# Sparse top-k search: the small bracket steps between two counts on GpSimd instead of VectorE, with a semaphore each way

## The chip, the cores and the metric

The kernel runs on one core of a Trainium2 chip. TensorE (PE in the rows) multiplies, VectorE (DVE) and ScalarE (ACT) do elementwise work and row sums, GpSimd (POOL) does small or irregular work, SyncE (SP) issues DMAs. The metric is the device time of one execution, in microseconds; lower is better.

## The reference: what is computed

One inference step of a one-layer decoder with three parallel head groups: windowed dilated attention (A), sparse attention (B) and cross-attention (C). The change touches B for the 4096-token prompt alone. For each query a scorer gives every earlier key a score, the 256 best keys are kept, and softmax attention runs over those:

```
dots  = einsum('nthd,nsd->ntsh', qi, ki) * IDX_DIM ** -0.5
score = einsum('ntsh,nth->nts', relu(dots), wi) * IDX_HEADS ** -0.5
score = where(arange(L) <= pos_q, score, -inf)
_, sel = top_k(score, 256)
...
p = softmax(q . k[sel] * HEAD_DIM ** -0.5, masked where sel > pos_q)
out = p . v[sel]
```

## The kernel before

Six stages run one after the other: memory projection, token projection, window and cross attention, **sparse attention** (`attend_sparse`), the sampled tokens, output projection. Barriers stand between them.

In the sparse stage the prompt is 32 tiles of 128 queries (t = 0 to 31); a tile of index t sees L = 128(t+1) keys, so a row of scores has 384 to 4096 columns. Three streams are woven into one fixed order, written out in "slots": a slot is one head n of one tile (6 heads each) and one chunk g of 512 keys.

- *Attention of tile t*: TensorE makes scores into one of four PSUM banks `SC`, VectorE adds the bias and finds the row minimum (`biased`, L1152 and L1158), ScalarE takes the exponential (L1067), TensorE turns it (L1025), ScalarE copies it out (L1075), TensorE multiplies with the values (L1035). `inverse` (L1164, L1169) makes one over the row sum on VectorE.
- *Index scores of tile t+2*: TensorE (L1008) into the same four banks, ScalarE's relu (L1084) into one of three `relu` buffers, VectorE adds them up in `X` (`add_index`, L1182 and L1185). It reads two tensors in SBUF, `relu` and `X`.
- *Search of tile t+1*: find a threshold that 251.5 ± 4 scores of each row pass, then take up to eight more. Its parts are spread over the slots of the tile (`parts_here`). ScalarE makes four sums over the row (`statistic`, L1093, L1097, L1102), two of which give centre and spread. VectorE then does `centre` (L1190) and `begin` (L1195 to L1199), eight **counts** (L1220) of how many scores are above the threshold, each in pieces of at most 1024 columns, then `mask`, `next_eight`, `take`, `bias`. Tiles 2 to 7 have one piece to a count, 8 to 15 two, 16 to 23 three, 24 to 31 four.

Between two counts stands a **bracket chain**: from the count in `CNT` the bracket `V`, `W` is narrowed and the next threshold `W + 1` worked out. All operands are columns of the small tile `p_col` (128 partitions, 1 to 4 columns). The steps depend on each other, and each is issued through

```
def link(ins_):
    done[0] += 1
    ins_.then_inc(step, 1)
    dve.wait_ge(step, done[0])
```

so each waits until the one before has written. After the last count three steps make `BAD`, which TensorE multiplies with itself (L1014) after waiting on `asked`; VectorE reads the result and goes into a slow exact search only if a row has failed. What has to wait for a chain: the first piece of the next count, ScalarE's second sum (for the centre), and nothing else. GpSimd does one memset in this stage.

Of the kernel before, what the change touches and what calls it, by code (L numbers as in the profile page):

```python
# [31 lines left out]
P = 128  # L32
# [718 lines left out]
def attend_sparse(nc, ins, outs, scr):  # L751
# [84 lines left out]
    for t in range(2, NT):  # L836
        n = len(pieces(t))
        first_step.append(first_step[-1] + 79 + SLOW_STEPS + (COUNTS + n if n > 1 else 0))
# [15 lines left out]
    with ExitStack() as ctx:  # L854
# [46 lines left out]
        step, stats, asked, told, picked = (sem(n) for n in ("step", "stats", "asked", "told", "picked"))  # L901
        block = ctx.enter_context(nc.Block())

        @block.gpsimd
        def _(pool):
            pool.memset(bq[:, :, :, :], 0.0).then_inc(cleared, 1)

# [149 lines left out]
        def _(act):  # L1057
# [29 lines left out]
            def statistic(t, i):  # L1087
# [7 lines left out]
                elif i == 1:  # L1095
                    act.wait_ge(step, first_step[t] + 1)
                    act.activation(G[:, 0:L], X[:, t % 2, 0:L], ACT.Relu, bias=col[:, MU:MU + 1],  # L1097
                                   accum_out=col[:, POS:POS + 1]).then_inc(stats, 1)
                else:
                    act.wait_ge(step, first_step[t] + 3)  # L1100
# [33 lines left out]
        def _(dve):  # L1134
# [52 lines left out]
            def centre(t):  # L1187
                L = P * (t + 1)
                dve.wait_ge(stats, 4 * (t - 2) + 1)
                link(dve.tensor_scalar(c(MU, 2), signs[:, 0:2], c(SUM), 1.0 / L, ALU.mult, ALU.mult))  # L1190

            def begin(t):
                L, x = P * (t + 1), X[:, t % 2, :]
                dve.wait_ge(stats, 4 * (t - 2) + 2)
                dve.tensor_tensor(x[:, L - P:L], x[:, L - P:L], causal[:, :], ALU.add)  # L1195
                dve.tensor_copy(c(V + 2, 2), search[:, t, 4:6])
                link(dve.tensor_scalar(c(SD), c(POS), 2 * 1.2533141 / L, None, ALU.mult))
                dve.scalar_tensor_tensor(c(V, 2), signs[:, 4:6], c(SD), c(MU, 2), ALU.mult, ALU.add)
                link(dve.scalar_tensor_tensor(c(W, 2), search[:, t, 0:2], c(SD), c(MU, 2), ALU.mult, ALU.add))  # L1199

            def around_zero(t):

                def pairs(i):
                    return c(i, 4).rearrange("q (z s) -> q z s", z=2)
                dve.wait_ge(stats, 4 * (t - 2) + 4)
                link(dve.tensor_scalar(c(ZF, 2), c(Z, 2), 0.5, P * (t + 1) / 2 - AIM, ALU.mult, ALU.add))
                link(dve.tensor_tensor(pairs(ZS), c(ZF, 2).unsqueeze(2).to_broadcast([P, 2, 2]),
                                       signs[:, 2:4].unsqueeze(1).to_broadcast([P, 2, 2]), ALU.mult))
                link(dve.tensor_scalar(c(ZP, 4), c(ZS, 4), 0.0, 1.0e30, ALU.is_lt, ALU.mult))
                dve.tensor_tensor(c(ZC, 4), signs[:, 16:20], c(ZP, 4), ALU.add)  # L1210
                link(dve.tensor_tensor(c(ZC + 4, 4), c(ZS, 4), c(ZP, 4), ALU.add))
                tried = c(ZC, 8).rearrange("q (a z s) -> q z a s", a=2, z=2)
                for z in range(2):
                    v = c(V, 4).rearrange("q (a s) -> q a s", a=2)
                    link(dve.tensor_tensor(v, v, tried[:, z, :, :], ALU.min))

            def count(t, k, i):
                a, w = pieces(t)[i]
                n = len(pieces(t))
                passed_ = dve.tensor_scalar(G[:, a:a + w], X[:, t % 2, a:a + w], c(W + 1), None, ALU.is_gt, ALU.add,  # L1220
                                            accum_out=c(CN + i) if n > 1 else c(CNT))
                if i < n - 1:
                    return
                link(passed_)
                if n > 1:
                    link(dve.tensor_scalar(c(CN_JUNK, n), c(CN, n), 1.0, None, ALU.mult, ALU.add, accum_out=c(CNT)))
                if k == COUNTS - 1:
                    link(dve.tensor_scalar(c(DEV), c(CNT), -AIM, None, ALU.add))
                    link(dve.tensor_tensor(c(DEV), c(DEV), c(DEV), ALU.mult))
                    link(dve.tensor_scalar(c(BAD), c(DEV), 16.0, None, ALU.is_gt))  # L1230
                    dve.sem_inc(asked, 1)
                    return
                link(dve.scalar_tensor_tensor(c(W + 2, 2), c(CNT).to_broadcast([P, 2]), AIM, signs[:, 2:4],
                                              ALU.subtract, ALU.mult))
                if k == 0:
                    dve.tensor_tensor(c(DEV), c(W + 2), c(SD), ALU.mult)
                link(dve.tensor_scalar(c(PEN, 2), c(W + 2, 2), 0.0, 1.0e30, ALU.is_lt, ALU.mult))
                link(dve.tensor_tensor(c(W2, 4).rearrange("q (a b) -> q a b", a=2),
                                       c(W, 4).rearrange("q (a b) -> q a b", a=2),
                                       c(PEN, 2).unsqueeze(1).to_broadcast([P, 2, 2]), ALU.add))  # L1240
                link(dve.tensor_tensor(c(V, 4), c(V, 4), c(W2, 4), ALU.min))
                if k == 1:
                    around_zero(t)
                if k == 0:
                    link(dve.scalar_tensor_tensor(c(W, 2), search[:, t, 2:4], c(DEV), c(W, 2), ALU.mult, ALU.add))
                else:
                    link(dve.tensor_tensor(c(DS, 2), col[:, V:V + 4:2], col[:, V + 1:V + 4:2], ALU.add))
                    link(dve.reciprocal(c(RS), c(DS + 1)))
                    link(dve.scalar_tensor_tensor(c(ST), c(V + 2), c(RS), c(DS), ALU.mult, ALU.mult))
                    link(dve.scalar_tensor_tensor(c(W, 2), c(ST).to_broadcast([P, 2]), c(V), signs[:, 0:2],  # L1250
                                                  ALU.subtract, ALU.mult))
# [34 lines left out]
            def part(t, name, *at):  # L1286
                {"centre": centre, "begin": begin, "count": count, "mask": mask, "eight": next_eight, "take": take,
                 "bias": make_bias}[name](t, *at)
# [830 lines left out]
def shape_tables():  # L2119
# [34 lines left out]
    signs = np.tile(np.concatenate([[-1, 1, 1, -1, 3, 5, 0, 0], TOPK - np.arange(1, 9),  # L2154
# [60 lines left out]
```

## Time and profile before

| | |
|---|---|
| median of 3 runs | 6534.11 us (6532.9 to 6580.6) |
| profiled execution: its own span | 6533.6 us |
| outside the span, to the median | 0.5 us |
| sparse stage in it | 2605 to 5560 us |
| busy over the span | PE 90%, DVE 57%, ACT 44%, POOL 1% |

Busy time of PE is modelled by the profiler; of the others it is measured. The three times are device times of whole executions; the profile is one execution, and its span runs from the first to the last instruction. An engine that waits on a semaphore holds everything behind it in its own queue.

### The profile page before, as it was taken

How to read it: one execution, taken by the hardware profiler on the slowest of the kernel's cores; microseconds unless marked ns; L12 is line 12 of the kernel's file. 1: busy time of each engine (PE TensorE's matmuls, PEld its weight loads, DVE VectorE, ACT ScalarE, POOL GpSimd, SP SyncE). 2: the span in 40 equal slices, each digit the busy share in tenths (PEclk: the TensorE clock that was granted, in tenths of full speed). 3: DMA queues.
4: the chain of work that ended last, by engine and by line, in shares of the span. 5: the costliest groups of instructions: out<-in, count | busy, mean ns of one | idle time of the engine just before them, and what ended most of it. 6: DMA issues, size and time to landing. Idle time of an engine off the chain costs nothing. (4 is left out here: it accounts for less than half of the span.)

```text
span 6533.6 us, 79784 instructions
## 1 busy us (share of the span) xinstructions
PE 5883.1 (90%) x25717; PEld 3491.1 (53%) x25717; DVE 3718.7 (57%) x10807; ACT 2857.3 (44%) x6063; POOL 92.3 (1%) x172
## 2 busy tenths in 40 slices
PE   5999999999899997678888999999999999987998
PEld 2444444444466765445555555566666666743444
DVE  1111111111265554888889898888888888363554
ACT  1222222222254544445555666666666665421332
POOL 0000000000000000000000000000000000000000
PEclk8999999999899999789999999999999999988999
DMA  3111111111500002111100000000000000123443
GB/s 131 43 45 55 43 45 55 43 45 50 151 30 28 33 28 83 36 42 32 34 17 7 12 7 12 7 7 12 7 7 7 7 3 5 53 101 107 153 154 115
DMA packets 215253, 301.97 MB, mean 46 GB/s; under 512 B 38115, under 2 KB 169891, under 8 KB 213731
## 3 DMA queue, kind: packets, MB, share of 16 engines
q1 hardware_dynamic: 202514, 256.85, 12.3%
q0 software_dynamic: 12368, 40.71, 1.6%
q8 instruction: 168, 2.75, 0.2%
q14 instruction: 203, 1.66, 0.1%
HBM read 189.98 MB, written 120.08 MB: 47 GB/s over the span
## 5 line engine op out<-in xcount | busy, mean ns | idle before, releaser
L453 PE MATMUL t_zp<-t_w,t_xT 128*128 128x512 f32 (+1 forms) x3696 | 1444.4, 551 | 42.5 <-DVE t_w L406 42.5
L1008 PE MATMUL p_SC<-p_ikT,p_iq 128*128 128x512 f32 (+3 forms) x2272 | 1103.2, 590 | 251.2 <-DVE p_mc L1152 248.8
L453 PEld LDWEIGHTS t_zp<-t_w,t_xT 128*128 128x128 f32 x3696 | 662.9, 192 | 779.2 <-issue 736.4
L1035 PEld LDWEIGHTS p_OP<-p_bv,p_PT 128*128 128x128 f32 x6336 | 870.2, 198 | 387.5 <-issue 343.3
L1084 ACT ACTIVATE p_relu<-p_SC 128x512 f32<-128x512 f32 (+3 forms) x1136 | 629.7, 564 | 612.9 <-PE p_SC L1008 513.2
L999 PE MATMUL p_SC<-p_bkT,p_bq 128*128 128x512 f32 (+3 forms) x1728 | 847.6, 573 | 20.9 <-DVE p_mc L1152 20.6
L1008 PEld LDWEIGHTS p_SC<-p_ikT,p_iq 128*128 128x128 f32 x2272 | 418.0, 196 | 817.4 <-DVE p_mc L1152 462.5
L1035 PE MATMUL p_OP<-p_bv,p_PT 128*128 128x64 f32 x6336 | 835.4, 275 | 9.8 <-ACT p_PT L1075 9.7
L288 ACT ACTIVATE t_z<-t_zp,t_rstd 128x512 f32<-128x512 f32 (+1 forms) x231 | 146.6, 635 | 1312.1 <-PE t_zp L453 1312.1
L1075 ACT ACTIVATE p_PT<-p_TP 128x512 f32<-128x512 f32 (+3 forms) x864 | 485.1, 562 | 483.0 <-PE p_TP L1025 481.7
L1220 DVE TENSOR_SCALAR_CACHE_REDUCE p_Y<-p_X,p_col 128x1024 bf16<-128x1024 f32 (+7 forms) x624 | 686.2, 1104 | 1.8 <-issue 0.3
L1185 DVE SCALAR_TENSOR_TENSOR p_X<-p_relu,p_iw,p_X 128x1024 f32<-128x1024 f32 (+7 forms) x546 | 608.1, 1114 | 89.6 <-ACT p_relu L1084 82.4
L1152 DVE CUSTOM_DVE_ANT_0 p_S<-p_SC,p_bias 128x512 f32<-128x512 f32 (+3 forms) x864 | 555.3, 643 | 165.2 <-PE p_SC L999 103.8
L1067 ACT ACTIVATE p_S<-p_S,p_negm 128x1024 f32<-128x1024 f32 (+7 forms) x480 | 477.4, 995 | 118.5 <-DVE p_mjunk L1158 81.5
L1025 PE MATMUL p_TP<-p_ident,p_S 128*128 128x128 f32 x3168 | 509.2, 281 | 18.7 <-ACT p_S L1067 18.6
L710 ACT ACTIVATE w_S<-w_S,w_o 128x256 f32<-128x256 f32 (+1 forms) x704 | 338.7, 482 | 416.7 <-DVE w_o L676 416.7
L2091 PE MATMUL f_zp<-f_w,f_mixT 128*128 128x512 f32 x1056 | 469.7, 604 | 0.0
L1025 PEld LDWEIGHTS p_TP<-p_ident,p_S 128*128 128x128 f32 x3168 | 396.7, 161 | 27.2 <-ACT p_S L1067 20.6
L685 DVE COPY w_PT<-w_TP 128x512 f32<-128x512 f32 (+1 forms) x352 | 226.6, 644 | 263.9 <-PE w_TP L620 263.7
L386 DVE COPY t_qT<-t_tp 128x512 f32<-128x512 f32 (+1 forms) x132 | 81.4, 654 | 448.4 <-PE t_tp L439 448.0
L638 PEld LDWEIGHTS w_OP<-w_v,w_PT 128*128 128x128 f32 x2052 | 250.6, 191 | 158.4 <-DVE w_PT L685 158.4
L2091 PEld LDWEIGHTS f_zp<-f_w,f_mixT 128*128 128x128 f32 x1056 | 203.2, 195 | 244.1 <-issue 244.1
(254 smaller groups left out, 5403.0 us busy)
## 6 DMA issues: line engine op xcount, KB each, us to landing
scr_qkT<-t_qT SPq DMA_DIRECT2D x33, 960.0 KB, 3.7
scr_part<-w_o POOLq DMA_DIRECT2D x96, 198.0 KB, 2.2
f_part<-scr_part SPq DMA_DIRECT2D x32, 594.0 KB, 4.7
t_x<-in_x_prompt SPq DMA_DIRECT2D x32, 512.0 KB, 3.8
f_gate<-scr_gate SPq DMA_DIRECT2D x32, 512.0 KB, 7.8
f_x<-in_x_prompt SPq DMA_DIRECT2D x32, 512.0 KB, 3.5
out_y_p<-f_y POOLq DMA_DIRECT2D x32, 512.0 KB, 6.8
p_iq<-scr_qkT SPq DMA_DIRECT2D x120, 128.0 KB, 2.8
```

What stands on the lines that cost most here:

```text
L453: mm = pe.matmul(zp[(NZ * p + c) % 2][:, 0:n], xT[:, p, k, :], w[:, k, a:a + n], start=(k == 0), stop=(k == KD - 1))
L999: pe.matmul(bank(ring["B", n, g])[:, 0:w], bq[:, t % 2, n % HEADS, :], bkT[:, 512 * g:512 * g + w], start=True, stop=True).then_inc(s_read ...
L1008: pe.matmul(bank(ring["I", t, k])[:, 0:w], iq[:, t % 2, h, :], ikT[:, 512 * c:512 * c + w], start=True, stop=True).then_inc(s_ready, 1)
L1025: mm = pe.transpose(TP[m % 2][:, b, :], S[:, n % 3, c0:c0 + P], ident[:, :])
L1035: mm = pe.matmul(OP[n % 2][:, 0:HD], PT[:, m % 2, b, :], bv[:, 4 * g + b, s * HD:(s + 1) * HD], start=(g == 0 and b == 0), stop=(last and ...
L1067: act.activation(S[:, n % 3, a:b], S[:, n % 3, a:b], ACT.Exp, scale=-1.0, bias=negm[:, p:p + 1], accum_out=lparts[:, p, big:big + 1]).then ...
L1075: act.activation(PT[:, m % 2, 0:nb, :], TP[m % 2][:, 0:nb, :], ACT.Copy).then_inc(pT_ready, 1)
L1084: act.activation(relu[:, j % 3, 512 * (c % 2):512 * (c % 2) + w], SC[r % 4][:, 0:w], ACT.Relu, scale=0.5)\
L1152: dve.tensor_tensor_reduce(S[:, n % 3, cols], SC[r % 4][:, 0:w], bias[:, cols], -SCALE, -FAR, ALU.add, ALU.min, mc[:, p, g:g + 1]).then_in ...
L1185: dve.scalar_tensor_tensor(x, r, w, x, ALU.mult, ALU.add).then_inc(idx_added, 1)
L1220: passed_ = dve.tensor_scalar(G[:, a:a + w], X[:, t % 2, a:a + w], c(W + 1), None, ALU.is_gt, ALU.add, accum_out=c(CN + i) if n > 1 else c ...
L2091: mm = pe.matmul(zp[2 * p + i][:, :], mixT[:, p, k * P:(k + 1) * P], w[:, k, i * 512:(i + 1) * 512], start=(k == 0), stop=(k == KD - 1))
```

## The change

GpSimd gets `centre`, the small part of `begin`, `around_zero` and all of the chain between counts (`narrow`). VectorE keeps the causal addition, the counts, `mask`, `next_eight`, `take` and `bias`. GpSimd waits for `counted` (one for each count) and `stats` (ScalarE's sums); VectorE's first piece of a count waits for `placed`, as do ScalarE's second sum and `take`. Some steps take another form: a `scalar_tensor_tensor` on two or four columns becomes a `tensor_scalar` for each column, a `reciprocal` becomes `pow` with -1, and the sum over a count's pieces becomes one or two adds. GpSimd's steps wait on one another through `bracket_step`.

```
+            def link(ins_):
+                done[0] += 1
+                ins_.then_inc(bracket_step, 1)
+                pool.wait_ge(bracket_step, done[0])
+            def centre(t):
+                L = P * (t + 1)
+                pool.wait_ge(stats, 4 * (t - 2) + 1)
+                pool.tensor_scalar(c(MU, 2), signs[:, 0:2], c(SUM), 1.0 / L, ALU.mult, ALU.mult).then_inc(placed, 1)
+                pool.wait_ge(placed, placed_at(t, 1))
+            def begin(t):
...
+                pool.tensor_copy(c(V + 2, 2), search[:, t, 4:6])
+                link(pool.tensor_scalar(c(SD), c(POS), 2 * 1.2533141 / L, None, ALU.mult))
+                for s in range(2):
+                    pool.tensor_scalar(c(V + s), signs[:, 4 + s:5 + s], c(SD), c(MU + s), ALU.mult, ALU.add)
+                pool.tensor_scalar(c(W), search[:, t, 0:1], c(SD), c(MU), ALU.mult, ALU.add)
+                pool.tensor_scalar(c(W + 1), search[:, t, 1:2], c(SD), c(MU + 1), ALU.mult, ALU.add).then_inc(placed, 1)
...
+            def around_zero(t):
...
+                for i in range(4):
+                    at = ZC + 4 * (i // 2) + i % 2
+                    last = pool.tensor_scalar(c(V + i), c(V + i), c(at), c(at + 2), ALU.min, ALU.min)
+                link(last)
+            def narrow(t, k):
+                n = len(pieces(t))
+                pool.wait_ge(counted, COUNTS * (t - 2) + k + 1)
+                if n == 1:
+                    link(pool.tensor_scalar(c(DEV), c(CNT), -AIM, None, ALU.add))
+                if n >= 3:
+                    link(pool.tensor_tensor(c(CN, n - 2), c(CN, n - 2), c(CN + 2, n - 2), ALU.add))
+                if n >= 2:
+                    link(pool.tensor_scalar(c(DEV), c(CN), c(CN + 1), -AIM, ALU.add, ALU.add))
+                if k == COUNTS - 1:
...
+                    pool.sem_inc(asked, 1)
+                    return
+                link(pool.tensor_scalar(c(W + 2, 2), signs[:, 2:4], c(DEV), None, ALU.mult))
...
+                link(pool.tensor_scalar(c(PEN, 2), c(W + 2, 2), 0.0, 1.0e30, ALU.is_lt, ALU.mult))
+                for i in range(4):
+                    last = pool.tensor_scalar(c(V + i), c(W + i), c(PEN + i % 2), c(V + i), ALU.add, ALU.min)
+                link(last)
...
+                    link(pool.tensor_tensor(c(DS, 2), col[:, V:V + 4:2], col[:, V + 1:V + 4:2], ALU.add))
+                    link(pool.tensor_tensor(c(RS), c(DS + 1), signs[:, 0:1], ALU.pow))
+                    link(pool.tensor_scalar(c(ST), c(V + 2), c(RS), c(DS), ALU.mult, ALU.mult))
+                    pool.tensor_scalar(c(W), c(V), c(ST), None, ALU.subtract)
+                    last = pool.tensor_scalar(c(W + 1), c(ST), c(V), None, ALU.subtract)
+                last.then_inc(placed, 1)
+                pool.wait_ge(placed, placed_at(t, k + 3))
...
             def count(t, k, i):
                 a, w = pieces(t)[i]
                 n = len(pieces(t))
+                if i == 0:
+                    dve.wait_ge(placed, placed_at(t, k + 2))
                 passed_ = dve.tensor_scalar(G[:, a:a + w], X[:, t % 2, a:a + w], c(W + 1), None, ALU.is_gt, ALU.add,
...
-                link(passed_)
...
+                if i == n - 1:
+                    passed_.then_inc(counted, 1)
```

The order on VectorE, late in the stage: tile 29, from the last piece of one count to the first of the next, before:

```order
L1220 TENSOR_SCALAR p_Y,p_col<-p_X,p_col 128x768
L1226 TENSOR_SCALAR p_col<-p_col 128x4 [waits p_step]
L1233 SCALAR_TENSOR_TENSOR p_col<-p_col,p_signs 128x2 [waits p_step]
L1237 TENSOR_SCALAR p_col<-p_col 128x2 [waits p_step]
L1238 TENSOR_TENSOR p_col<-p_col 128x4 [waits p_step]
L1241 TENSOR_TENSOR p_col<-p_col 128x4 [waits p_step]
L1247 TENSOR_TENSOR p_col<-p_col 128x2 [waits p_step]
L1248 RECIPROCAL p_col<-p_col 128x1 [waits p_step]
L1249 SCALAR_TENSOR_TENSOR p_col<-p_col 128x1 [waits p_step]
L1250 SCALAR_TENSOR_TENSOR p_col<-p_col,p_signs 128x2 [waits p_step]
L1152 ISA p_S,p_mc<-p_SC,p_bias 128x128 [waits p_s_ready,p_step]
```

and VectorE now, at the same place, on to the next count (L1244 and L1250 are the old L1152 and L1158, L1277 the old L1185, L1289 the old L1220):

```order
L1289 TENSOR_SCALAR p_Y,p_col<-p_X,p_col 128x768
L1244 ISA p_S,p_mc<-p_SC,p_bias 128x128 [waits p_s_ready]
L1244 ISA p_mc 128x1
L1250 TENSOR_SCALAR p_mjunk,p_negm<-p_mc 128x8 [waits p_s_biased,p_exp_done]
L1277 SCALAR_TENSOR_TENSOR p_X<-p_relu,p_iw,p_X 128x1024 [waits p_idx_added,p_relu_done]
L1289 TENSOR_SCALAR p_Y,p_col<-p_X,p_col 128x1024 [waits p_placed]
```

The nine steps have left VectorE; what stood between them and the next count now follows the count at once, and the next count waits for GpSimd.

GpSimd, the same chain of a tile with three or four pieces (it had no instruction here before):

```order
L961 TENSOR_TENSOR p_col<-p_col 128x2 [waits p_counted,p_placed]
L963 TENSOR_SCALAR p_col<-p_col 128x1 [waits p_bracket_step]
L971 TENSOR_SCALAR p_col<-p_signs,p_col 128x2 [waits p_bracket_step]
L974 TENSOR_SCALAR p_col<-p_col 128x2 [waits p_bracket_step]
L976 TENSOR_SCALAR p_col<-p_col 128x1 [waits p_bracket_step]
L976 TENSOR_SCALAR p_col<-p_col 128x1 x3
L984 TENSOR_TENSOR p_col<-p_col 128x2 [waits p_bracket_step]
L985 TENSOR_TENSOR p_col<-p_col,p_signs 128x1 [waits p_bracket_step]
L986 TENSOR_SCALAR p_col<-p_col 128x1 [waits p_bracket_step]
L987 TENSOR_SCALAR p_col<-p_col 128x1 [waits p_bracket_step]
L988 TENSOR_SCALAR p_col<-p_col 128x1
```

Thirteen instructions in nine dependent steps stand in the place of nine steps on VectorE.

VectorE early in the stage, tile 6 (one piece to a count), from one count to the next, now:

```order
L1289 TENSOR_SCALAR p_Y,p_col<-p_X,p_col 128x896 [waits p_placed]
L1244 ISA p_S,p_mc<-p_SC,p_bias 128x256 [waits p_s_ready]
L1244 ISA p_mc 128x1
L1250 TENSOR_SCALAR p_mjunk,p_negm<-p_mc 128x2 [waits p_s_biased,p_exp_done]
L1289 TENSOR_SCALAR p_Y,p_col<-p_X,p_col 128x896 [waits p_placed] x2
```

The last row is two counts one behind the other: nothing of VectorE's is left between them.

## Rows read from the trace of the kernel before

**Rows 1.** The page: busy share in 40 slices, and the clock granted to TensorE.

```profile
PE   5999999999899997678888999999999999987998
DVE  1111111111265554888889898888888888363554
PEclk8999999999899999789999999999999999988999
```

**Rows 2.** Busy time by stretch: span, PE, PEld, DVE, ACT, POOL, clock, DMA share, GB/s.

```profile
2605.00:5560.00 2955.00, 2653.39 (x12696) 1704.65 (x12695) 2552.73 (x7263) 1781.68 (x3263) 0.00 (x0) 0.96 0.05 15
2605.00:2900.00 295.00, 211.31 (x812) 130.50 (x811) 240.54 (x953) 135.45 (x335) 0.00 (x0) 0.83 0.16 45
3800.00:4400.00 600.00, 564.80 (x2742) 359.98 (x2741) 527.67 (x1368) 383.45 (x677) 0.00 (x0) 0.99 0.03 9
```

**Rows 3.** Who waited for whom, sparse stage: us in total, times, longest.

```profile
PE p_SC L1008 <- DVE p_mc L1152: 248.8, 189, 5.8
DVE p_X L1185 <- ACT p_relu L1084: 82.4, 110, 2.5
DVE p_X L1195 <- ACT p_Y L1097: 64.0, 30, 3.6
DVE p_col L1190 <- ACT p_Y L1093: 32.5, 23, 2.6
DVE p_S L1152 <- PE p_SC L999: 24.3, 26, 3.0
PE p_SC L999 <- DVE p_mc L1152: 20.6, 14, 6.3
```

**Rows 4.** VectorE's timeline, tile 29: start, length, instruction.

```profile
5208.99 0.08 DVE L1220 DVE_READ_ACCUMULATOR p_Y<-p_X,p_col 128x1 f32 x1
5209.11 0.16 DVE L1226 TENSOR_SCALAR_CACHE_REDUCE p_col<-p_col 128x4 f32<-128x4 f32 x1
5209.31 0.16 DVE L1233 SCALAR_TENSOR_TENSOR p_col<-p_col,p_signs 128x2 f32<-128x2 f32 x1
...
5210.76 0.22 DVE L1250 SCALAR_TENSOR_TENSOR p_col<-p_col,p_signs 128x2 f32<-128x2 f32 x1
5211.01 0.29 DVE L1152 CUSTOM_DVE_ANT_0 p_S<-p_SC,p_bias 128x128 f32<-128x128 f32 x1
...
5211.59 1.28 DVE L1185 SCALAR_TENSOR_TENSOR p_X<-p_relu,p_iw,p_X 128x1024 f32<-128x1024 f32 x1
5212.79 1.27 DVE L1220 TENSOR_SCALAR_CACHE_REDUCE p_Y<-p_X,p_col 128x1024 bf16<-128x1024 f32 x1
```

**Rows 5.** VectorE's timeline, tile 6: a chain and the next count.

```profile
2804.09 0.16 DVE L1233 SCALAR_TENSOR_TENSOR p_col<-p_col,p_signs 128x2 f32<-128x2 f32 x1
...
2805.53 0.22 DVE L1250 SCALAR_TENSOR_TENSOR p_col<-p_col,p_signs 128x2 f32<-128x2 f32 x1
2805.78 1.15 DVE L1220 TENSOR_SCALAR_CACHE_REDUCE p_Y<-p_X,p_col 128x896 bf16<-128x896 f32 x1
```

**Rows 6.** VectorE's groups in the stage: busy us, mean ns, idle before.

```profile
L1250 DVE SCALAR_TENSOR_TENSOR p_col<-p_col,p_signs 128x2 f32<-128x2 f32 x180 | 39.8, 221 | 6.3
L1237 DVE TENSOR_SCALAR p_col<-p_col 128x2 f32<-128x2 f32 x210 | 35.3, 168 | 6.2
L1255 DVE SCALAR_TENSOR_TENSOR p_Y<-p_Y,p_X 128x1024 f32<-128x1024 bf16 (+4 forms) x78 | 82.0, 1051 | 1.8 <-DVE p_col L1230 1.5
```

**Rows 7.** GpSimd's timeline: two tiny memsets, two of 384 columns.

```profile
0.41 0.10 POOL L2191 MEMSET const-float32-1.0<- 128x1 f32 x1
0.45 0.11 POOL L2191 MEMSET const-bfloat16-1.0<- 128x1 bf16 x1
5686.70 0.42 POOL L1468 MEMSET d_qa<- 128x384 f32 x1 [3109.60 <-POOLq L854]
5687.06 0.42 POOL L1468 MEMSET d_qb<- 128x384 f32 x1
```

**Rows 8.** VectorE's only tiny memset.

```profile
L1282 DVE MEMSET p_bias<- 128x64 uint32 x1 | 0.1, 112 | 0.0
```

More of the change, by code:

```diff
@@ L837, in attend_sparse, with placed_at @@
         n = len(pieces(t))
-        first_step.append(first_step[-1] + 79 + SLOW_STEPS + (COUNTS + n if n > 1 else 0))
+        first_step.append(first_step[-1] + 6 + n + (n > 1) + SLOW_STEPS)
+    def placed_at(t, i):
+        return (COUNTS + 2) * (t - 2) + i
     ring, ring_users = {}, []
@@ L905, in _, with c @@
         def _(pool):
-            pool.memset(bq[:, :, :, :], 0.0).then_inc(cleared, 1)
+            def c(i, n=1):
+                return col[:, i:i + n]
+            done = [0]
+            def link(ins_):
[7 more added lines that the diff above has]
+                pool.wait_ge(placed, placed_at(t, 1))
@@ L908, in _ @@
+            pool.memset(bq[:, :, :, :], 0.0).then_inc(cleared, 1)
+            pool.wait_ge(const_in, 128)
+            for t in range(2, NT):
+                centre(t)
+                begin(t)
+                for k in range(COUNTS):
+                    narrow(t, k)
         @block.sync
@@ L1099, in statistic @@
                 else:
-                    act.wait_ge(step, first_step[t] + 3)
+                    act.wait_ge(step, first_step[t] + 1)
                     act.wait_ge(stats, 4 * (t - 2) + i)
@@ L1194, in begin @@
                 dve.wait_ge(stats, 4 * (t - 2) + 2)
[L1195 to L1215, printed above, removed]
+                link(dve.tensor_tensor(x[:, L - P:L], x[:, L - P:L], causal[:, :], ALU.add))
             def count(t, k, i):
@@ L1227, in count @@
[L1227 to L1251, printed above, removed]
+                if i == n - 1:
+                    passed_.then_inc(counted, 1)
@@ L1286, in part @@
             def part(t, name, *at):
-                {"centre": centre, "begin": begin, "count": count, "mask": mask, "eight": next_eight, "take": take,
-                 "bias": make_bias}[name](t, *at)
+                if name != "centre":
+                    {"begin": begin, "count": count, "mask": mask, "eight": next_eight, "take": take,
+                     "bias": make_bias}[name](t, *at)
             def search_all(t):
@@ L2153, in shape_tables @@
     edge = -TIE * (SEQ + 1)
-    signs = np.tile(np.concatenate([[-1, 1, 1, -1, 3, 5, 0, 0], TOPK - np.arange(1, 9),
+    signs = np.tile(np.concatenate([[-1, 1, 1, -1, 3, 5, 0, 0], TOPK - AIM - np.arange(1, 9),
                                     [0, 0, -edge, edge]]), (P, 1)).astype(f)
```

40 lines of the change are left out of this document (29 added, 11 removed).

## The prediction, made before the changed kernel ran

> **What bounds the kernel now.** I read the page's slices first: everything the change touches lies in slices 16 to 34, where VectorE is 80 to 90% busy and TensorE 80 to 99% [rows 1]. The table by stretch then says that these are two near limits, not one. Of the 2955 us of the stage TensorE is busy 2653 and VectorE 2553; TensorE is the tighter from the middle on, 565 of 600 us against 528, and VectorE in the first 295 us, 241 against 211 [rows 2]. The list of waits says why TensorE is not full: of its 302 us of idle time in the stage it spends 248.8 + 20.6 = 269 waiting for a bank that VectorE empties (`biased`) [rows 3]. VectorE in turn waits 82 + 24 us for relus and scores and 64 + 32 us for ScalarE's two sums [rows 3]. So a microsecond taken from VectorE can pay at most until TensorE is full, and a microsecond added to it is paid nearly in full.
>
> **What is removed.** In tile 29 a chain runs from 5209.07, the end of the last piece, to 5211.01, the next instruction: 1.93 us for nine steps, some 0.20 from start to start although one is busy for 0.16 to 0.22 [rows 4]. Tiles with one piece lack the first step: 2804.05 to 2805.78, 1.73 us [rows 5]. I measured all 210 chains that end in a new threshold in VectorE's timeline; they come in six lengths. In the 24 tiles with several pieces it is 1.35 after the first count, 3.20 after the second (`around_zero` adds seven steps) and five times 1.93: 14.2 us. In the other six it is 1.16, 3.00 and five times 1.73: 12.8 us. 24 x 14.2 + 6 x 12.8 = 418 us. To this come, for each of 30 tiles, four steps after the last count (0.75), five in `begin` (0.75), `centre` (0.25) and the `vals` step (0.15), all at the same price a step: 57 us. **Removed: 475 us** of VectorE's time, busy and link gaps together; the busy part of a step's line is 35 to 40 us over 180 to 210 chains [rows 6].
>
> **What is added: a wait.** The first piece of a count now waits for GpSimd. It is covered by what VectorE has between that chain and the count. Going through the same 210 places: 142 have 1.6 us or more there, which is one `biased` and one index add (tile 29: 5211.01 to 5212.79 [rows 4]), 30 have 0.5 to 1.2 us, 38 nothing (tile 6, [rows 5]; 5211.01 and 2805.78 are the two patterns). The mean is 1.44 us, 302 us in all, of which 0.86, or 180 us, is the index add. Behind the waiting count in VectorE's queue stand the next `biased`, for which TensorE's banks wait, and the next index add, for which the three relu buffers wait.
>
> **The price of a GpSimd step** is what decides, and no row shows one: GpSimd has done memsets only. For a linked step, the nearest rows give two ways up from VectorE. A tiny memset takes 0.10 us on GpSimd [rows 7]. VectorE's takes 0.112 for 64 columns, of which the columns are 60 ns at the 0.94 ns that 128 columns more cost a count (1.15 and 1.27 us for 896 and 1024 [rows 4, 5]), so 0.05 without them [rows 8]. By the difference a GpSimd step is VectorE's plus 0.05: 0.165 + 0.05 + 0.035 of gap = 0.25. By the ratio it is 0.165 x 2 + 0.035 = 0.37. I take 0.33, nearer to the ratio, because a memset reads nothing and these steps read up to three operands, on which VectorE too spends 0.22 instead of 0.16, and because `pow` takes the place of a reciprocal. For a step that waits for nothing, two memsets start 0.04 apart [rows 7], and the ceiling is 0.33, no overlap at all; I take 0.20.
>
> The chain of three or four pieces has nine linked steps and four others: 9 x 0.33 + 4 x 0.20 = 3.77; with one or two pieces eight and four, 3.44. After the second count 14 and 8 (6.2; 5.9), after the first 6 and 5 (3.0; 2.65). Add 0.1 for the two handovers, some 0.05 each, as between 5209.07 and 5209.11 [rows 4]. Sixteen tiles have three or four pieces, fourteen one or two: 80 x 3.87 + 70 x 3.54 + 16 x 6.32 + 14 x 5.99 + 16 x 3.08 + 14 x 2.75 = 830 us for the 210 chains. `begin` on GpSimd (1.56 us) has 1.8 us of cover in most tiles and none in five, 8 us. Less the cover of 302: **VectorE waits 537 us** where 475 are gone, **+62**.
>
> This holds if GpSimd runs at full pace beside VectorE. What it does beside an index add no row tells. If it stands still for the whole of each add, 200 us of the cover (180, and 20 before the first count) are worth nothing, and the balance is +262. I take half of that, **+162**.
>
> The Trainium skill, SBUF — State Buffer, section "SBUF: two separate sides", says that a VectorE operation with two inputs in SBUF and a GpSimd operation that reads SBUF exclude each other for a whole instruction. The index add is such an operation; no row here shows the two side by side, so it stands as a rival below.
>
> **From VectorE's queue to the time.** Of the +162 some is absorbed: while VectorE stands, relus and scores that it would wait for are made, 106 us today [rows 3], and about a third of that goes: -35. `centre` no longer stops VectorE for 32 us, but `begin` behind it waits for the later sum, so I count half: -16. Against that, TensorE gets a lower clock where it is less busy: 0.83 where it is busy 72% of the time, 0.99 at 94% [rows 2]. Its share of the stage would fall from 90% to 86%; one to two hundredths of clock on 2653 us is 27 to 53, of which half is on the path: +25. Sum 162 - 35 - 16 + 25 = **+136**. The other edits I cost at nothing. The last count's four steps (some 1.3 us) are hidden behind `mask`, 1.05 us a piece [rows 6], and `next_eight`, which is as long; without that cover they would cost 30 x 1.3 = 39 us. `asked` comes later by half a microsecond, slots ahead of the multiplication that needs it. GpSimd's queue holds nothing else, neither DMAs nor work of others, in this stage.
>
> The sum is made against the profiled execution, whose span of 6533.6 us is 0.5 below the median; 6534 + 136 = **6670 us**.
>
> **Rivals.**
>
> *Cheap steps (faster).* If linked steps cost the floor of 0.25 and free ones 0.04, a chain is 2.2 to 2.4 us, nearly all of it covered where an add stands between. VectorE waits 237 us and gains 238. TensorE then fills up: half of its 269 us of waiting goes at best, and the early tiles gain nothing, since nothing covers them. 6534 - 100 = about 6430. For it: GpSimd's memsets overlap perfectly [rows 7]. Against it: a memset neither reads nor computes. It decides below a mean chain of some 3.3 us, which is 1.93 + 1.44.
>
> *GpSimd stands still beside every index add.* The +262 of above, -40 and -16 for what is absorbed, +40 for the clock: 6780. By the Trainium skill's rule this is what happens at my step prices; SBUF — State Buffer names the pair of ports that both engines would need. What speaks for it in the rows is only that the add reads `relu` and `X`, both in SBUF.
>
> *Dear steps.* At 0.37 for linked and 0.33 for free steps a chain is 4.3 to 4.7 us and the balance +274, or +482 if the adds hold it too; `pow` or three operands may cost more than any step that I could compare. That gives 6534 + 0.9 x 480 = 6970.
>
> *Break-even.* Steps at 0.30 and 0.15 without a hold give a balance near zero; the 32 us at `centre` and the clock cancel. 6500 to 6580.
>
> The Trainium skill has a rule against the whole move: GPSIMD Engine Reference, section "Engine selection", would leave elementwise work on VectorE and calls GpSimd about twice as slow for two-input operations. If that factor held for these tiny steps too, it would give the 0.37 of the ratio, and the balance would be that of the dear steps. No row here shows such an operation on GpSimd.
>
> **How the numbers follow.** Forecast (6600 to 6720) 0.32; standing still (6720 to 6850) 0.19; dear steps (over 6850) 0.12; break-even 0.13; cheap steps 0.24. I call a change within 1%, 65 us, no change, which is about what this kernel's measurement can tell apart. Break-even is that, but for a little on either side: faster 0.25, same 0.14, slower 0.61. The range holds 8 in 10: it leaves out the better half of the cheap-step case at the bottom, below 6440, and most of the dear one at the top, above 6940. Both signs are in it because the price of a step is bounded only from 0.25 to 0.37. The forecast's own range is 6600 to 6740.
>
> **What would show it.** In the profile after, VectorE's largest idle group should be the count, waiting for `p_col` on GpSimd: 240 waits of 2 to 4 us, 500 to 740 in total. The start-to-start distance of the nine GpSimd steps should be near 0.33, and larger for those that start while an index add runs; if that is not so, half of my hold term is wrong. TensorE's waits for `biased` should grow from 269 to some 380, in lumps, and most in the tiles before 8, where no work lies between counts. The busy time of VectorE falls by some 418 us whatever happens. I would be wrong at the root if the GpSimd chain took less than 3 us, or if the waits for GpSimd were there and the span did not follow them, because TensorE had enough banks ahead.

## The result, and the profile after

The changed kernel takes 7032.04 us (median of 4, 7027.57 to 7067.37) where the one before takes 6539.09: a ratio of **1.0749**, 95% interval 1.0704 to 1.0794, 493 us slower. I forecast 6670 (136 us slower) and a range up to 6940; the sign was right, the size wrong by more than three times.

The page's slices, which answer to [rows 1]: PE, VectorE, GpSimd, and TensorE's clock.

```profile
PE   6999999998999974667788888888888888987998
DVE  1111111111655543455566666676666676553554
POOL 0000000000000016544433333322222222100000
PEclk8999999999999997788899999999999999998999
```

VectorE is nowhere above seven tenths busy in the stage, GpSimd is at its busiest in the early tiles, and TensorE's busy share, nine tenths before in the middle and late part of the stage, is now eight. The table by stretch, columns as in [rows 2], for the stage, which now runs to 6060:

```profile
2605.00:6060.00 3455.00, 2807.32 (x12699) 1793.23 (x12698) 2171.04 (x4777) 1785.76 (x3264) 1174.31 (x3188) 0.90 0.05 13
```

VectorE's busy time has fallen by 382 us, from 2553 to 2171, and yet the stage is 500 us longer. TensorE, which does the same work, is busy for 154 us more (2807 against 2653), at a granted clock of 0.90 instead of 0.96. The list of waits, columns as in [rows 3]:

```profile
DVE p_Y L1289 <- POOL p_col L988: 781.0, 179, 7.9
PE p_SC L1100 <- DVE p_mc L1244: 491.5, 199, 14.6
DVE p_X L1277 <- ACT p_relu L1176: 115.2, 148, 2.2
PE p_SC L1091 <- DVE p_mc L1244: 112.6, 48, 16.0
DVE p_X L1282 <- ACT p_Y L1189: 88.9, 28, 7.0
DVE p_Y L1289 <- POOL p_col L982: 87.7, 30, 3.8
DVE p_S L1244 <- PE p_SC L1091: 53.4, 57, 2.4
...
DVE p_X L1274 <- ACT p_relu L1176: 20.7, 22, 3.0
...
DVE p_Y L1289 <- POOL p_col L935: 19.0, 25, 1.9
```

The new wait is there, at 234 places: 781 + 88 + 19 = **888 us**. TensorE's waits for `biased` went from 269 to 604 (491.5 + 112.6).

A chain of tile 29 as in [rows 4], now on GpSimd: its timeline with start, length, instruction.

```profile
5634.02 0.20 POOL L961 TENSOR_TENSOR p_col<-p_col 128x2 f32<-128x2 f32 x1 [11.71 <-DVE p_Y L1289]
5634.32 0.31 POOL L963 TENSOR_SCALAR p_col<-p_col 128x1 f32<-128x1 f32 x1
5634.72 0.32 POOL L971 TENSOR_SCALAR p_col<-p_signs,p_col 128x2 f32<-128x2 f32 x1
5635.13 0.25 POOL L974 TENSOR_SCALAR p_col<-p_col 128x2 f32<-128x2 f32 x1
5635.48 2.46 POOL L976 TENSOR_SCALAR p_col<-p_col 128x1 f32<-128x1 f32 x4
5638.03 0.20 POOL L984 TENSOR_TENSOR p_col<-p_col 128x2 f32<-128x2 f32 x1
5638.30 0.57 POOL L985 TENSOR_TENSOR p_col<-p_col,p_signs 128x1 f32<-128x1 f32 x1
5638.98 0.34 POOL L986 TENSOR_SCALAR p_col<-p_col 128x1 f32<-128x1 f32 x1
5639.42 0.29 POOL L987 TENSOR_SCALAR p_col<-p_col 128x1 f32<-128x1 f32 x1
5639.69 0.28 POOL L988 TENSOR_SCALAR p_col<-p_col 128x1 f32<-128x1 f32 x1
```

It takes 5.95 us from the start of the first step to the end of the last, where VectorE took 1.93. Between the end of a linked step and the start of the next lie 0.07 to 0.11 us. The four steps of L976 should take 4 x 0.36; one of them was held here for 1 us. The view of the tile `p_col` shows how far that goes (shortest, median, longest of a step, in ns):

```profile
L976 POOL TENSOR_SCALAR p_col<-p_col x840: 358/375/1482, 2622.0 to 6030.0; 128x1 f32<-128x1 f32 x168
L971 POOL TENSOR_SCALAR p_col<-p_signs,p_col x210: 299/318/1409, 2620.6 to 6028.2; 128x2 f32<-128x2 f32 x105
L974 POOL TENSOR_SCALAR p_col<-p_col x210: 242/248/1319, 2621.2 to 6028.6; 128x2 f32<-128x2 f32 x105
L984 POOL TENSOR_TENSOR p_col<-p_col x180: 194/197/1257, 2630.4 to 6030.4; 128x2 f32<-128x2 f32 x180
L985 POOL TENSOR_TENSOR p_col<-p_col,p_signs x180: 557/569/1646, 2630.7 to 6030.7; 128x1 f32<-128x1 f32 x180
```

Shortest and median agree; the longest is about 1.1 us above, most of one index add (1.28 us). VectorE's timeline at one such place:

```profile
5614.08 1.29 DVE L1277 SCALAR_TENSOR_TENSOR p_X<-p_relu,p_iw,p_X 128x1024 f32<-128x1024 f32 x1
5622.35 1.28 DVE L1289 TENSOR_SCALAR_CACHE_REDUCE p_Y<-p_X,p_col 128x1024 bf16<-128x1024 f32 x1 [6.98 <-POOL p_col L988]
```

and GpSimd's, one step of it:

```profile
5614.32 1.23 POOL L971 TENSOR_SCALAR p_col<-p_signs,p_col 128x2 f32<-128x2 f32 x1
```

The step that takes 0.32 elsewhere starts 0.24 us into the add and ends 0.2 after it. The next count then waits 6.98 us with all that is queued behind it; some 0.9 us of this is the hold, the rest is the long chain after a second count.

This place is the rule. Of GpSimd's 3188 steps in the stage 202 are lengthened by more than 0.15 us, and every one of them runs beside an operation of VectorE that reads two tensors in SBUF: an index add (L1277, L1274) or the mask (L1298). Of the steps that start 0.06 us or more into an index add or a mask, 167 of 170 are lengthened. Of the 338 that start beside a `biased`, which reads one tensor in PSUM and one in SBUF, none is.

### The profile page after: what moved, and what is told of

Its sections match the earlier page's. It is cut to its first block and busy times, and to the rows that moved or that the text cites. A ratio compares the mean times of both kernels' runs of the same rounds, so it can differ in the third digit from the quotient of the medians.

```text
span 7029.8 us, 80582 instructions
## 1 busy us (share of the span) xinstructions
PE 6035.6 (86%) x25717; PEld 3577.0 (51%) x25717; DVE 3337.8 (47%) x8323; ACT 2861.5 (41%) x6063; POOL 1266.8 (18%) x3360
## 5 line engine op out<-in xcount | busy, mean ns | idle before, releaser
L1100 PE MATMUL p_SC<-p_ikT,p_iq 128*128 128x512 f32 (+3 forms) x2272 | 1168.8, 618 | 493.1 <-DVE p_mc L1244 491.5
L1127 PEld LDWEIGHTS p_OP<-p_bv,p_PT 128*128 128x128 f32 x6336 | 909.7, 206 | 419.2 <-issue 369.8
L1289 DVE TENSOR_SCALAR_CACHE_REDUCE p_Y<-p_X,p_col 128x1024 bf16<-128x1024 f32 (+7 forms) x624 | 687.4, 1106 | 887.7 <-POOL p_col L988 781.0
L1100 PEld LDWEIGHTS p_SC<-p_ikT,p_iq 128*128 128x128 f32 x2272 | 440.3, 206 | 1091.4 <-DVE p_mc L1244 702.3
L1091 PE MATMUL p_SC<-p_bkT,p_bq 128*128 128x512 f32 (+3 forms) x1728 | 887.1, 597 | 113.5 <-DVE p_mc L1244 113.5
L1127 PE MATMUL p_OP<-p_bv,p_PT 128*128 128x64 f32 x6336 | 871.1, 282 | 15.9 <-ACT p_PT L1167 15.7
L1277 DVE SCALAR_TENSOR_TENSOR p_X<-p_relu,p_iw,p_X 128x1024 f32<-128x1024 f32 (+7 forms) x546 | 608.6, 1115 | 121.1 <-ACT p_relu L1176 115.2
L1244 DVE CUSTOM_DVE_ANT_0 p_S<-p_SC,p_bias 128x512 f32<-128x512 f32 (+3 forms) x864 | 554.7, 643 | 187.9 <-PE p_SC L1091 132.5
L1117 PE MATMUL p_TP<-p_ident,p_S 128*128 128x128 f32 x3168 | 527.7, 288 | 25.0 <-ACT p_S L1159 24.7
L1117 PEld LDWEIGHTS p_TP<-p_ident,p_S 128*128 128x128 f32 x3168 | 414.4, 166 | 34.6 <-ACT p_S L1159 27.2
L1091 PEld LDWEIGHTS p_SC<-p_bkT,p_bq 128*128 128x128 f32 x1728 | 282.0, 205 | 126.1 <-DVE p_mc L1244 122.7
L976 POOL TENSOR_SCALAR p_col<-p_col 128x1 f32<-128x1 f32 x840 | 337.0, 422 | 22.0
```

The source lines that it names most:

```text
L1091: pe.matmul(bank(ring["B", n, g])[:, 0:w], bq[:, t % 2, n % HEADS, :], bkT[:, 512 * g:512 * g + w], start=True, stop=True).then_inc(s_read ...
L1100: pe.matmul(bank(ring["I", t, k])[:, 0:w], iq[:, t % 2, h, :], ikT[:, 512 * c:512 * c + w], start=True, stop=True).then_inc(s_ready, 1)
L1117: mm = pe.transpose(TP[m % 2][:, b, :], S[:, n % 3, c0:c0 + P], ident[:, :])
L1127: mm = pe.matmul(OP[n % 2][:, 0:HD], PT[:, m % 2, b, :], bv[:, 4 * g + b, s * HD:(s + 1) * HD], start=(g == 0 and b == 0), stop=(last and ...
L1244: dve.tensor_tensor_reduce(S[:, n % 3, cols], SC[r % 4][:, 0:w], bias[:, cols], -SCALE, -FAR, ALU.add, ALU.min, mc[:, p, g:g + 1]).then_in ...
L1277: dve.scalar_tensor_tensor(x, r, w, x, ALU.mult, ALU.add).then_inc(idx_added, 1)
```

## The experiments

Times are compared through the ratio to the kernel before, timed beside each experiment on the same chip; a step of 0.01 is 65 us. A "handover" is one engine's wait for another's semaphore.

**e1, a chain of one step.**

```
                 pool.wait_ge(counted, COUNTS * (t - 2) + k + 1)
+                if k < COUNTS - 1:
+                    pool.tensor_scalar(c(V), c(V), 1.0, None, ALU.mult).then_inc(placed, 1)
+                    pool.wait_ge(placed, placed_at(t, k + 3))
+                    return
...
-                    pool.tensor_scalar(c(BAD), c(DEV), 16.0, None, ALU.is_gt).then_inc(placed, 1)
+                    pool.tensor_scalar(c(BAD), c(DEV), 3.0e38, None, ALU.is_gt).then_inc(placed, 1)
```

> The changed kernel with the chain between two counts cut to one tiny GpSimd step, which leaves out the narrowing of the bracket (and the threshold of the check after the last count is raised so that the slow search is not entered); handovers, counts and all long rows stay. Theory A, the length of the GpSimd chain is the cost: VectorE's waits for GpSimd, 888 us in the changed kernel, nearly vanish, VectorE has 475 us less than before the change, and the time falls below before, to 6400 (half of TensorE's 269 us of waiting won). Theory B, the handover from engine to engine costs: a wait of some 1 us stays at each of 210 places and the time is 6700 or more. Theory C, TensorE is the bound once VectorE is relieved: 6500 to 6540, no gain.

Measured: 6271.7 us, ratio **0.9596** (0.9565 to 0.9628), some 264 us below the kernel before the change. Its stretch of the stage and its waits:

```profile
2605.00:5280.00 2675.00, 2544.11 (x12686) 1669.89 (x12687) 2170.11 (x4779) 1781.89 (x3260) 178.25 (x556) 0.99 0.06 17
```

```profile
DVE p_X L1281 <- ACT p_relu L1180: 188.8, 266, 2.4
PE p_SC L1104 <- DVE p_mc L1248: 94.3, 73, 4.3
...
DVE p_S L1248 <- PE p_SC L1095: 45.3, 94, 2.2
...
DVE p_X L1278 <- ACT p_relu L1180: 29.0, 35, 3.0
DVE p_Y L1293 <- POOL p_col L935: 18.9, 25, 2.1
...
DVE p_Y L1293 <- POOL p_col L959: 15.3, 38, 0.4
```

With one step to a chain 34 us of waiting for GpSimd are left (18.9 + 15.3), so theory A holds, and B and C fall. VectorE's 441 us of relief (475 - 34) are worth 264, a rate of 0.6: TensorE is busy 95% of this stage, and VectorE's waits for relus and scores have grown from 109 (82 + 24 in [rows 3], 2 more at the first head's add) to 263 us. The gain is about twice the 134 us that I had expected. What I had left out is TensorE's own time: the stage is 280 us shorter (2675 against 2955), of which 171 are idle time of TensorE that is gone (302 before, 131 now) and 109 are busy time that is gone (2544 against 2653), with the clock at 0.99 instead of 0.96.

**e2, a shorter chain.**

```
-                    link(pool.tensor_tensor(c(RS), c(DS + 1), signs[:, 0:1], ALU.pow))
-                    link(pool.tensor_scalar(c(ST), c(V + 2), c(RS), c(DS), ALU.mult, ALU.mult))
+                    link(pool.tensor_scalar(c(ST), c(DS), 0.5, None, ALU.mult))
...
```

> The changed kernel with the pow step (0.57 us) and the three-operand step behind it (0.34) replaced by one step that takes half of the interval; this leaves out the interpolation, and the check after the last count is raised as before. By the changed kernel's rows the chain after counts two to seven is 0.66 + 0.44 - 0.31 = 0.79 us shorter, 142 us in 180 chains. Theory A: all of it stands on VectorE's path, waits fall from 888 to about 745, and the time by 142 to 170 us, to some 6880. Theory B (handover) or the hold beside index adds as the main cost: under 60 us of change.

Measured: 6880.99 us, ratio 1.0536 (1.0505 to 1.0568), 0.0213 or 139 us below the changed kernel (103 to 175). By GpSimd's timeline the 210 chains add up to 1036 us, 146 less than the 1182 of the changed kernel. VectorE's counts, columns as in [rows 6]:

```profile
L1288 DVE TENSOR_SCALAR_CACHE_REDUCE p_Y<-p_X,p_col 128x1024 bf16<-128x1024 f32 (+7 forms) x624 | 687.4, 1106 | 750.6 <-POOL p_col L987 644.1 <-POOL p_col L982 87.9 <-POOL p_col L935 18.7
```

The waits fell by 137 us, from 888 to 751, as theory A has it. The theory that handovers or the hold are the main cost, under 60 us, falls.

**e3, a longer chain.**

```
                 link(pool.tensor_scalar(c(PEN, 2), c(W + 2, 2), 0.0, 1.0e30, ALU.is_lt, ALU.mult))
+                for _ in range(2):
+                    link(pool.tensor_scalar(c(PEN, 2), c(PEN, 2), 1.0, 0.0, ALU.mult, ALU.add))
```

> The changed kernel with two more linked GpSimd steps (0.25 busy and about 0.1 between them each) in every chain of the 210; the result of the chain is unchanged. Theory A: the waits grow by 2 x 0.34 x 210 = 143 us and the time by 143 to 170, to about 7190, 1.1 us of time for 1 us of chain. Rival, as I had it in the prediction: part of a longer wait is absorbed by what VectorE would wait for anyway, 0.84 of it, 7150.

Measured: 7167.17 us, ratio 1.0965 (1.0933 to 1.0996), 0.0216 or 141 us above the changed kernel (105 to 177). But the chain did not grow by the 143 us that I had expected. In the view of `p_col` the two added steps, which work in place with two constants, have a line of their own:

```profile
L976 POOL TENSOR_SCALAR p_col<-p_col x420: 191/194/1273, 2622.8 to 6135.5; 128x2 f32<-128x2 f32 x140
```

One takes 0.19 us, 0.27 from start to start, and the 210 chains add up to 1293 us, 110 more than in the changed kernel. The waits grew by 106:

```profile
L1291 DVE TENSOR_SCALAR_CACHE_REDUCE p_Y<-p_X,p_col 128x1024 bf16<-128x1024 f32 (+7 forms) x624 | 687.4, 1106 | 993.7 <-POOL p_col L990 869.0 <-POOL p_col L984 105.3 <-POOL p_col L935 19.3
```

With e2: around the changed kernel **a microsecond of chain is about a microsecond of time**, both ways. From e2 to e3 the chains grow by 257 us and the time by 281 (251 to 310), a rate of 1.09 (0.98 to 1.20). The profiled executions alone, 6877 and 7142 us, give 1.03. The 0.84 of my prediction (136 of time for 162 of waits) lies outside that interval; 1.0 and 1.1 can't be told apart.

**e4 and e5, does an index add hold GpSimd?** The same edit in the changed kernel and in the one before.

```
-                if h == 0:
-                    dve.scalar_tensor_tensor(x, r, w, ties[:, a:b], ALU.mult, ALU.add).then_inc(idx_added, 1)
-                else:
+                if h > 0:
                     dve.wait_ge(idx_added, j)
-                    dve.scalar_tensor_tensor(x, r, w, x, ALU.mult, ALU.add).then_inc(idx_added, 1)
+                if h == 7:
+                    dve.scalar_tensor_tensor(x, r, w, ties[:, a:b], ALU.mult, ALU.add).then_inc(idx_added, 1)
+                else:
+                    dve.tensor_scalar(x, r, w, None, ALU.mult, ALU.add, accum_out=spare[:, 0:1]).then_inc(idx_added, 1)
...
```

> The changed kernel with seven of the eight index adds of each stretch made to read one tensor in SBUF instead of two: relu times weight, with a row sum as third output, as long as the old add but for a 0.08 us read of the sum. It leaves out the running sum (only the last head's product stays in the scores, the relu is a plain copy so that the scores still spread, and the threshold of the check after the last count is raised). To be read against its twin made from the kernel before. Theory H (an index add holds GpSimd): GpSimd's steps of over 1 us vanish but for one add in eight, the mean chain falls from about 5.4 to about 4.8 us, the waits from 888 to 760 to 780 us, and the distance to the twin is 350 to 400 us instead of 493. Rival, the long steps have another cause or other work takes their place: distance 470 to 500.

> The kernel before the change with the same replacement of seven of eight index adds as in the run before it, and the same things left out. It is the twin against which that is read: the added reads of the sum cost VectorE 0.08 us x 546, some 40 us, so 6540 to 6580 under every theory.

Measured: e4 (in the changed kernel) 6925.51 us, ratio 1.0592 (1.0575 to 1.0610), and e5 (in the one before) 6539.73, ratio 1.0002 (0.9987 to 1.0017). The distance is 386 us (371 to 401) instead of 493: seven of eight adds that read one tensor instead of two give back **107 us**. The groups of GpSimd in e4, mean in ns:

```profile
L977 POOL TENSOR_SCALAR p_col<-p_col 128x1 f32<-128x1 f32 x840 | 301.2, 380 | 21.9
L972 POOL TENSOR_SCALAR p_col<-p_signs,p_col 128x2 f32<-128x2 f32 x210 | 73.6, 351 | 20.0
L975 POOL TENSOR_SCALAR p_col<-p_col 128x2 f32<-128x2 f32 x210 | 60.3, 287 | 17.9
```

against the changed kernel's

```profile
L976 POOL TENSOR_SCALAR p_col<-p_col 128x1 f32<-128x1 f32 x840 | 337.0, 422 | 22.0
L971 POOL TENSOR_SCALAR p_col<-p_signs,p_col 128x2 f32<-128x2 f32 x210 | 115.9, 552 | 19.9
L974 POOL TENSOR_SCALAR p_col<-p_col 128x2 f32<-128x2 f32 x210 | 82.8, 394 | 17.9
```

The means come down to near the medians, the 210 chains from 1182 to 1068 us, and VectorE's waits from 888 to 772. In e4 451 steps of GpSimd start beside a one-input add, which is as long as the old one (1108 ns against 1115), and none of them is lengthened by 0.15 us. Theory H is shown: it is the second tensor and not the length of VectorE's operation. The Trainium skill, SBUF — State Buffer, section "SBUF: two separate sides", says just this: the shared ports go to one side for a whole instruction when VectorE reads two tensors in SBUF. The 1.23 us beside the add and these 107 us agree with it. The twin shows that the replacement itself costs nothing; the 40 us that I had expected for its added reads did not come.

**e6, the handover alone.** Before, with a tiny GpSimd step after each chain that the next count waits for:

```
+                for k in range(COUNTS - 1):
+                    pool.wait_ge(ping, (COUNTS - 1) * (t - 2) + k + 1)
+                    pool.tensor_scalar(ball[:, 0:1], signs[:, 0:1], 1.0, None, ALU.mult).then_inc(pong, 1)
...
+                if i == 0 and k > 0:
+                    dve.wait_ge(pong, (COUNTS - 1) * (t - 2) + k)
...
+                dve.sem_inc(ping, 1)
```

> The kernel before the change, all chains still on VectorE, and after each of the 210 chains one tiny GpSimd step that the next count waits for: a handover each way and nothing else. Theory A (the chain's length is what costs, the handovers little): 0.25 us of step and some 0.15 of handovers lie under the cover at 172 of the 210 places and show at 38, 15 us or so; 6540 to 6560. Theory B (the handovers cost by themselves): 60 us or more, over 6595.

Measured: 6576.91 us, ratio 1.0075 (1.0053 to 1.0098), 35 to 64 us more, between the theories. The two rows that show it:

```profile
L1230 DVE TENSOR_SCALAR_CACHE_REDUCE p_Y<-p_X,p_col 128x1024 bf16<-128x1024 f32 (+7 forms) x624 | 686.2, 1104 | 17.8 <-POOL p_ball L913 17.4 <-issue 0.2
L913 POOL TENSOR_SCALAR p_ball<-p_signs 128x1 f32<-128x1 f32 x210 | 44.0, 210 | 2945.5 <-DVEq L1262 2945.5
```

Only the 38 uncovered places wait for GpSimd, 0.46 us each, 17 us, as expected. Most of the rest is in the list of waits:

```profile
DVE p_S L1160 <- DVE p_col L1260: 24.1, 126, 0.3
```

At the 172 covered places 0.185 us now lie between the last step of the chain and the next `biased`, where 0.034 did before: 0.15 us more each, 26 us. What stands there is the added `sem_inc` in VectorE's own queue, which the changed kernel has not. The 17 and the 26 make the 43 of these 35 to 64 us. Theory B falls: the wait for GpSimd itself is 17 us, as in e1.

**e7, VectorE's own queue.** Before, with two more linked steps in VectorE's chain (the edit of e3 on `dve`).

> The kernel before the change with two more linked VectorE steps in each of the 210 chains, 0.20 us each: 84 us more in VectorE's queue. It asks what a microsecond added to VectorE's queue costs in time without any GpSimd. If one to one, 6618; if it is partly absorbed by waits that VectorE has anyway, as I had it, 0.84 of it, 6605; if TensorE were the bound, under 6560.

Measured: 6615.65 us, ratio 1.0121 (1.0104 to 1.0138), 79 us (68 to 90) for 84, by the timeline 86: a rate of 0.92 (0.79 to 1.05). A microsecond more in VectorE's queue is paid nearly in full, as the prediction has it; its 0.84 can't be told from 1.0 here. TensorE as the bound, under 6560, is excluded.

**e8, filling TensorE.** The changed kernel with one more matmul ahead of each turn:

```
                 m = first_chunk[n] + g
+                if m >= 2:
+                    pe.wait_ge(pT_ready, m - 1)
+                if tile_of(n) >= 2:
+                    pe.matmul(TP[m % 2][:, 0:2, :].rearrange("q a b -> q (a b)"), ident[:, :], ikT[:, 0:256],
+                              start=True, stop=True)
                 if g == 0:
                     pe.wait_ge(exp_done, first_exp[n + 1])
-                if m >= 2:
-                    pe.wait_ge(pT_ready, m - 1)
```

> The changed kernel with one more matmul of 256 columns in TensorE's queue ahead of each of the turns of tiles 2 to 31, some 850, about 0.3 us each, 250 us in all; its result is overwritten by the turn. It asks how much of the 500 us is TensorE's lower clock (0.90 in the stage, 0.96 before). If the clock carries the 90 to 100 us that the VectorE balance leaves over, the clock in the stage rises to 0.95, the index matmul falls from 618 to about 600 ns, VectorE's waits for TensorE and ScalarE fall by 50 to 100 us and the time to about 6960. Rival: the added matmuls stand where TensorE is not waiting, VectorE's waits for scores grow, and the time rises by 50 us or more although the clock rises.

Measured: 7138.45 us, ratio 1.0917 (1.0894 to 1.0940), 110 us slower than the changed kernel. The added matmul and the index matmul:

```profile
L1114 PE MATMUL p_TP<-p_ikT,p_ident 128*128 128x256 f32 x1704 | 578.4, 422 | 0.0
L1100 PE MATMUL p_SC<-p_ikT,p_iq 128*128 128x512 f32 (+3 forms) x2272 | 1116.6, 596 | 354.7 <-DVE p_mc L1247 353.9
```

The clock in the stage rose from 0.90 to 0.94 and the index matmul fell from 618 to 596 ns. But the added work was twice what I had sized: 852 matmuls of two passes each, 578 us busy instead of 250. VectorE's waits for scores grew from 53 to 119 us and those for relus from 136 to 177. The rival holds for this filler; what the lower clock costs by itself stays open.

**h1 and h2, middle ways.** The chains between counts stay on VectorE; GpSimd does the centre and the steps after the last count (h1), and `begin`'s small steps too (h2). The core of h1:

```
+            for t in range(2, NT):
+                pool.wait_ge(stats, 4 * (t - 2) + 1)
+                pool.tensor_scalar(c(MU, 2), signs[:, 0:2], c(SUM), 1.0 / (P * (t + 1)), ALU.mult, ALU.mult)\
+                    .then_inc(placed, 1)
...
+                pool.wait_ge(counted, t - 1)
...
+                pool.tensor_scalar(c(BAD), c(DEV), 16.0, None, ALU.is_gt).then_inc(placed, 1)
```

> A middle way: the chains between two counts stay on VectorE as before the change; GpSimd does only what nothing waits for at once, the centre of the row and the steps after the last count. Theory A: VectorE loses 4 to 5 steps a tile, about 1.0 us x 30 = 30 us, and does not stop for ScalarE's first sum (32 us); the time is 20 to 50 us below before, 6485 to 6515. Rival: begin waits for the second sum in place of the centre, and TensorE takes the rest: no change within 10 us.

> The middle way of h1 with the small steps of begin on GpSimd as well (2.1 us there by the changed kernel's rows, against 0.7 on VectorE, with 1.8 us of cover in most tiles, 1.3 of which is an index add that holds GpSimd). Theory A: the wait of the first count is 0.3 to 1.5 us, the 0.7 us gained in VectorE's queue is given back, the time is that of h1 (0.9967 of before) or up to 0.5% above it. Rival, without a hold: 10 to 20 us better than h1.

Measured: h1 6512.72 us, ratio **0.9967** (0.9947 to 0.9986); h2 6512.41, ratio **0.9958** (0.9941 to 0.9974). Both are a little faster than the kernel before the change, h1 by 9 to 35 us, h2 by 17 to 39, 0.3 and 0.4%; between the two no difference can be told. In h1 nothing waits for GpSimd at a count; in h2 25 tiles do, 19.5 us in all, against some 21 (30 x 0.7) that the move of `begin` takes from VectorE, as theory A has it:

```profile
L1251 DVE TENSOR_SCALAR_CACHE_REDUCE p_Y<-p_X,p_col 128x1024 bf16<-128x1024 f32 (+7 forms) x624 | 686.3, 1104 | 20.8 <-POOL p_col L931 19.5
```

## Why the prediction was right in its sign and wrong in its size

- **What is removed, 475 us**: the counts' chains are gone as said. VectorE's busy time fell by 382 us. The 418 that I gave for it at the end of the prediction is the length of the chains with the gaps between their steps, so it was no forecast of busy time; 475 us less 382 leaves 93 for these gaps.
- **The price of a GpSimd step: this is the step that failed.** I took 0.33 for a linked and 0.20 for a free step. Undisturbed chains (the shortest of each kind) take 4.89 with three or four pieces, 4.60 with two, 4.50 with one; 7.76, 7.45 and 7.37 after the second count; 3.89, 3.59 and 3.94 after the first (this last one is held in every tile: in e4 it takes 3.49, which is 3 us in all). Over the 210 places that is 1053 us; my prices give 830 - 21 of handovers = 809. **Short by 244 us.** In an undisturbed chain a linked step is about 0.39 from start to start, beyond the 0.37 that I had as the end of the range, and a free one (L976, 0.36; L988, 0.27) does not overlap, which was my ceiling of 0.33. The memsets of [rows 7] were the wrong yardstick. The rows put the price on the form of the step: 0.19 to 0.25 with constants, 0.28 to 0.32 with one per-partition scalar, 0.34 to 0.38 with two, 0.57 for `pow`.
- **The hold**: I counted half, 100 us; all 210 chains add up to 1182 us, 130 more than undisturbed ones, of the 200 that I had as the most. e4 with e5 gave 107 for seven of eight adds. Short by 30.
- **The cover, 302 us, and the handovers**: right by luck in their sum. VectorE's work between a count and the next is 286 us over the 210 places, near the 302. Another 70 us of its own waits, for relus and others, lie there too. A handover takes 0.15 us from a count to GpSimd and 0.035 back, 43 us in all, where I had 21. 1182 + 43 - 286 - 70 = 869, and 19 for `begin` (I had 8) make the measured 888; without handovers and waits it would be 1182 - 302 + 19, nearly the same.
- **From queue to time**: I took the net, +162, and made +136 of it. The net of the measured waits is 888 - 475 = +413, and the time moved by 493. The waiting that I expected to be absorbed (-35) had grown instead: relus and scores are 109 us before, 263 in e1, still 189 in the changed kernel, so 80 us more. ScalarE's sums, my -16, gave back 8 (64 + 32.5 before, 89 now). 413 + 80 - 8 = 485, against 493 measured.
- **Gain and loss at different rates**: in e1 the chains' going away is worth 264 us for 441 of relief, 0.6, with TensorE 95% busy. Putting 854 us of waits back (888 - 34) takes 757 us, the distance from e1 to the changed kernel, 0.89. That the two add up to 493 is so by construction; the two rates are what is measured.
- **The clock, +25**: TensorE's share of the stage fell to 81%, not 86, its granted clock from 0.96 to 0.90, and its busy time grew by 154 us. How much of that is on the path no run separates.
- **The rivals**: it is the one with dear steps, which I gave 0.12. Its 6970 was still 60 too low. That both that rival and the hold came true together I had in its upper price, +482, and cut at a range of 6940.
- **The signs**: 234 waits came as forecast, but longer, and steps beside an add were longer, as said. TensorE's waits for `biased` grew by 335 us, not 110, and not mostly before tile 8: by 85 us in the six tiles from 2 to 7 (14 a tile), and by 79 to 91 in each eight after them (10 to 11 a tile).
- **The cover elsewhere**: `take` and `asked` wait for nothing measurable, as said.
- The page of the Trainium skill, GPSIMD Engine Reference, section "Engine selection", gives a factor of about two against VectorE for two-input operations. Here a tiny one takes 197 ns (L984) against 161 on VectorE, a factor of 1.2; steps with two per-partition scalars take 0.34 to 0.38 against the 0.22 of the steps they replace, and `pow` 0.57 against 0.16 for the reciprocal. The page's advice was right for this move, its factor is not that of such small steps.

## What to carry to other kernels

Before a dependent chain is moved to another engine, multiply its steps by that engine's price for the same form, with its operands; a memset is no yardstick for it. The wait that is added is the chain on the new engine less the work that lies between it and its consumer, and it has to be shorter than the chain on the old one: here, in the mean of the 210 places, a chain of 5.6 us (5.0 undisturbed) stands against 1.99 + 1.44. What has no consumer nearby, as the centre and the last check, can go at a small gain; and relief and added wait are to be priced apart, since the first pays less and less as the next engine fills up (0.6 here) and the second does not (0.9 from e1 to the changed kernel, about 1 around it).

## What the runs showed of the hardware that I had not expected

- GpSimd's price goes by the form of a tiny step: 0.19 to 0.20 us for `tensor_tensor`, 0.19 to 0.25 for `tensor_scalar` with constants alone (e3, e6, L974), 0.28 to 0.32 with one per-partition scalar (L988, L971), 0.34 to 0.38 with two (L986, L976), 0.57 for `pow` (L985).
- Independent `tensor_scalar` steps on GpSimd start 0.27 to 0.36 us apart, one behind the other, although tiny memsets start 0.04 apart [rows 7]. Two independent `tensor_tensor` steps of `around_zero` (L947 and L948, 0.20 us each) start 0.15 apart and overlap.
- A VectorE operation with two tensors in SBUF holds a GpSimd step that starts beside it until it ends (0.32 becomes 1.23), and itself is not lengthened: the index add has a mean of 1115 ns in the changed kernel and 1114 before. One-input operations of the same length hold nothing (e4).
- One `sem_inc` of its own in VectorE's queue, behind a linked step, costs 0.15 us each time (e6).
